# Where a decoder block's output and MLP weights are loaded: at the projections' end, or beside later gates

## The chip, the cores and the metric

The kernel runs on all 8 cores of one Trainium2 chip. Each core computes a quarter of the rows of one of the two sequences and writes its own part of the output. The metric is device time in microseconds (us) of the slowest core. The engines are PE (TensorE), ACT (ScalarE), DVE (VectorE), POOL (GpSimd) and SP (SyncE, here only an issuer of DMAs).

## The reference

A decoder block over `x` of 2 x 8192 x 1024 (f32). In short:

```
h = rms_norm(x); z = h @ w_in + b_in            # splits into latents, keys, queries, values, two gates
o_mla = causal attention, 8 heads of 96 (64 + 32 rotary), values 64
o_fox = causal attention, 8 heads of 64, with cumulative log forget gates
merged = sigmoid(ga) * (o_mla @ w_o_mla) + sigmoid(gb) * (o_fox @ w_o_fox)
x = x + rms_norm(merged @ w_out)
m = square(relu(rms_norm(x) @ w_ff1)) @ w_ff2   # 1024 -> 4096 -> 1024
x = x + rms_norm(m)
```

## The kernel before, in words

A core owns 2048 rows, in four tiles of 512, j = 0 to 3; it projects keys and values of all 8192 rows of its sequence. The attention of tile j goes over the first (j+1)/4 of the keys, so tile 3's is the longest. The program first projects; from early on the attention of tiles 0, 1, 2 is merged into the projections, step by step. Behind the projections the attention of tile 3 (`xs3`) is merged with the list `ps`: the gates of tiles 3 (second half), 2 and 1, tile 0's attention products, gates, output products and the MLP's first product, and so on.

A gate is `gate(j, oc)`, oc = 0 to 7: two products of 512 columns (one for each mixer), tanh on ACT into one of two buffers of `tg` (`gate_ev`), and for j > 0 a store of 512 KB to HBM, `sg_st`, issued by ACT (`SG<-tg`, L1541). The tanh of gate oc+2 waits for the store of gate oc (`tg_freed`). Tile 0's gates are used at once and not stored.

**Who decides on an order.** `make_plan` emits tasks with a planned time. `Plan.orders` then simulates the engines and DMA queues and writes down the order in which each engine takes its tasks. In this simulation a task is ready when what it waits for is over; tasks of one name keep their order, and a free engine takes, of the ready ones, the one with the smallest planned time. A POOL load whose name begins with w or f gets a `pace`: in the simulation it is not ready before the last PE product that was planned ahead of it. A pace is no wait in the program; the waits are those in the engines' functions:

```
        if eng == "pool" and name[0] in "wf" and is_dma(name) and self.last:
            self.pace[task] = self.last
```

**The loads at stake**, all issued by POOL in the order of its queue:
- `ho_ld(j)`: the rows of tile j, 1 MB. All wait until the projections are over. `ho_ld(0)` also waits for gate (2,7), whose rows it overwrites.
- `ot_ld(j, m)`: attention output of tile j and mixer m, 0.5 MB. Waits for the projections' end and for the store of that output; (1,0) also for tile 0's transposes.
- `wout_ld(kc)`, kc = 0 to 7: a block of `w_out`, 0.5 MB of f32 in HBM, converted to 256 KB of bf16 on the way. Waits for the projections' end; blocks 4 to 7 also for gate (1,7), whose rows lie in their place. The first output product of tile 0, `W(0, 0)`, waits for all eight.
- `ff1_ld(kc)`, kc = 0 to 7: a block of `w_ff1`, 2 MB of f32, 1 MB of bf16. Waits for the projections' end; block 3 also for gate (3,7), blocks 4 to 7 for gate (0,7).
- `xo_ld(0, 0)`: the residual rows, 0.5 MB, planned behind tile 0's products, waits for the projections' end only.
- `mg(j, oc)`: the sum of the two gated products (`mgT<-mtmp`, L2021), a POOL operation. `W(0, 0)` waits for `mg(0, 7)`.

Of the kernel before, what the change touches and what calls it, by code (L numbers as in the profile page):

```python
# [251 lines left out]
def make_plan():  # L252
    P = Plan()
# [189 lines left out]
    def pool_now(*task):  # L443
        return lambda: P.on("pool", 0, *task)
# [54 lines left out]
    def gate(j, oc):  # L499
        for mixer in range(2):  # L500
            gate_part(j, oc, mixer)
# [105 lines left out]
    def load_ot(j, m):  # L607
        P.on("pool", 0, "ot_ld", j, m)

    def oT(j, i):  # L610
        y(450, "oT", j, i)
        P.on("dve", 250, "oT_ev", j, i)
# [30 lines left out]
    def ot_steps(j):  # L643
        halves = [[(0.5, lambda i=i: oT(j, i)) for i in (2 * m, 2 * m + 1)] for m in range(2)]
        if j == 2:
            halves = [[(0.0, lambda m=m: load_ot(j, m))] + halves[m] for m in range(2)]
        return halves[0] + halves[1]

    def post_steps(j):
        if j:  # L650
            out = [(0.0, lambda oc=oc: P.on("pool", 0, "sg_ld", j, oc)) for oc in range(2)]
            out += [(1.9, lambda oc=oc: Yp(j, oc)) for oc in range(8)]
        else:
            out = [x for oc in range(8) for x in ((3.5, lambda oc=oc: gate(j, oc)), (1.9, lambda oc=oc: Yp(j, oc)))]
        for t in range(4):
            out.append((3.7, lambda t=t: W(j, t)))
            if t:
                out.append((0.6, lambda t=t: WB(j, t - 1)))
        out.append((0.6, lambda: WB(j, 3)))
        return out  # L660
# [19 lines left out]
        return out  # L680

    ps = [(0.0, lambda: P.on("pool", 0, "ho_ld", 2)), (0.0, lambda: P.on("pool", 0, "ho_ld", 1))]
    loads = [pool_now("wout_ld", 0), lambda: (pool_now("wout_ld", 1)(), pool_now("wout_ld", 2)(), pool_now("wout_ld", 3)())] + [pool_now("ff1_ld", i) for i in range(4)] + [pool_now("wout_ld", i) for i in range(4, 8)]
    for j in (3, 2, 1):
        for oc in range(4 if j == 3 else 0, 8):
            ps.append((3.5, lambda j=j, oc=oc: gate(j, oc)))
            if oc % 2:
                ps.append((0.0, loads.pop(0)))
            if j == 2 and oc in (0, 2, 4):
                ps.append((0.0, lambda m=((0, 0), (0, 1), (1, 1))[oc // 2]: load_ot(*m)))  # L690
    ps += ot_steps(0)
    first = post_steps(0)
    ps.append((0.0, lambda: load_ot(1, 0)))
    first[16:16] = [(0.0, lambda t=t: P.on("pool", 0, "xo_ld", 0, t)) for t in (0, 1, 2)]
    tail = ot_steps(1) + first[16:]
    for i in range(4):
        tail.insert(6 + 3 * i, (0.0, pool_now("ff1_ld", 4 + i)))
    ps += first[:16] + tail
    for j in (1, 2):
        steps = post_steps(j)  # L700
        steps = steps[:10] + (ot_steps(2) if j == 1 else []) + steps[10:]
# [135 lines left out]
def build_program(dbg=False):  # L837
    nc = bass.Bass("TRN2", target_bir_lowering=False)
    plan, ybank, first_users = make_plan()
    order = {e: plan.walk(e) for e in ENGINES}  # L840

# [1530 lines left out]
```

## Time and profile before

| | before |
|---|---|
| median of 3 runs | 2015.0 us (2014.06 to 2018.18) |
| the profiled execution | 2000.65 us; spans of the cores 1978.0 to 1999.0 us |
| PE busy | 1880.5 us (94%) |
| ACT busy | 1299.4 us (65%) |
| DVE, POOL busy | 775.2 us (39%), 466.8 us (23%) |
| the chain that ended last | PE 80%, DMA 6%, ACT 5% |

All rows are of the slowest core, core 0, where no other is named, and times count from its first instruction. PEclk is the mean granted clock of TensorE as a share of full speed. DMA is the mean busy share of the core's 16 DMA engines. A DMA row's duration is the time of issuing it; "to landing" is the time from its issue to its arrival. Transfers that convert show their written size in the profile (1024 KB for an MLP block), half of what they read.

### The profile page before, as it was taken

To read this page: it belongs to the slowest core of one execution; us is meant where nothing else is said; L and a number is where in the kernel's file an instruction comes from. 1 tells how busy PE (TensorE), PEld (TensorE's weight loads), DVE (VectorE), ACT (ScalarE), POOL (GpSimd) and SP (SyncE) were. 2 spreads that over 40 slices of the span, in tenths; PEclk is the share of its full clock that TensorE was granted. 3 is DMA by queue.
4 is the path that set the end of the run, shared out by engine and by line. 5 is a ranking of instruction groups with operands and counts; after the bars stand their busy time and mean duration, and the time that the engine had idled before them with its cause. 6 is when DMAs were issued, how large, how long until landed. Compare 5 with 4: busy or idle time off the path is not lost.

```text
span 1999.0 us, 50756 instructions; the slowest of 8 cores (1978.0 to 1999.0 us)
## 1 busy us (share of the span) xinstructions
PE 1880.5 (94%) x18534; PEld 1102.0 (55%) x18534; DVE 775.2 (39%) x1597; ACT 1299.4 (65%) x1840; POOL 466.8 (23%) x566
## 2 busy tenths in 40 slices
PE   4897998999999999999999989999999999999998
PEld 2454665566666666655555655565555554444443
DVE  4776766555646643300001242234333457111101
ACT  3664665788888888877899878887857742121221
POOL 8421111111011110110001122334454444121221
PEclk9998999999999999999999999999999999999999
DMA  6694675677546445687643495546655645464201
GB/s 152 190 252 144 203 205 158 182 191 217 161 117 183 148 134 148 157 248 185 175 133 103 115 216 155 152 131 164 180 150 152 170 131 169 158 211 142 70 1 63
DMA packets 136697, 315.43 MB, mean 158 GB/s; under 512 B 28716, under 2 KB 68551, under 8 KB 132616
## 3 DMA queue, kind: packets, MB, share of 16 engines
q1 hardware_dynamic: 109682, 218.79, 37.1%
q0 software_dynamic: 22112, 80.18, 17.3%
q10 hardware_dynamic: 4662, 13.22, 1.8%
q8 instruction: 155, 2.54, 0.5%
q14 instruction: 86, 0.70, 0.1%
HBM read 253.94 MB, written 96.40 MB: 175 GB/s over the span
## 4 chain that ended last, share of the span: by engine, by line
PE 80%; DMA 6%; ACT 5%; issue 3%; DVE 3%; POOL 1%; SPq 1%; ACTq 0%; DVEq 0%; POOLq 0%
PE yb L1167 24%; PE sp L1305 20%; PE oa L1328 11%; PE sp L1380 6%; ACT PT L1599 4%; PE sp L1167 4%; PE oa L1380 3%; PE yb L1380 3%; PE yb L1351 2%; DMA SG<-tg 2%; PE oa L1167 2%; PE yb L1194 1%; DMA KT<-KR 1%; DMA Vf<-vst 1%; DMA xo_t<-xo 1%
## 5 line engine op out<-in xcount | busy, mean ns | idle before, releaser
L1599 ACT ACTIVATE PT<-sp 128x1024 bf16<-128x1024 f32 x960 | 941.0, 1022 | 219.3 <-PE sp L1305 196.5
L1305 PE MATMUL sp<-QQ,KT 96*128 96x512 bf16 (+12 forms) x3328 | 637.4, 300 | 35.1 <-ACT PT L1599 20.1
L1328 PEld LDWEIGHTS oa<-VV,PT 128*128 128x128 bf16 x7680 | 357.1, 98 | 182.0 <-issue 6.2
L1328 PE MATMUL oa<-VV,PT 128*128 128x65 bf16 x7680 | 393.1, 194 | 0.8 <-issue 0.4
L1305 PEld LDWEIGHTS sp<-QQ,KT 96*128 96x128 bf16 (+1 forms) x3328 | 238.2, 98 | 173.4 <-issue 64.3
L1167 PE MATMUL yb<-h2T,wG 128*128 128x512 bf16 x544 | 139.5, 381 | 5.3 <-ACT tg L1581 5.3
L1989 POOL COPY hTo<-hT 128x256 bf16<-128x256 bf16 x64 | 56.1, 896 | 330.2 <-DVE hT L1455 290.4
L1167 PE MATMUL yb<-wfv,hT 128*128 128x512 bf16 x424 | 108.5, 389 | 6.1 <-DVE qmst L1455 3.2
L1599 ACT ACTIVATE PD<-sp 128x512 bf16<-128x512 f32 (+3 forms) x256 | 94.0, 443 | 17.1 <-PE sp L1310 13.4
L1799 DVE RECIPROCAL rd<-oa 128x4 f32<-128x4 f32 x64 | 11.5, 179 | 230.1 <-PE oa L1328 229.7
L1167 PE MATMUL yb<-hT,wfk 128*128 128x512 bf16 x376 | 91.0, 379 | 1.6 <-issue 0.8
L1901 POOL TENSOR_TENSOR ast<-rl 128x512 bf16<-128x512 bf16 x64 | 66.5, 1041 | 100.3 <-DVE rl L1846 100.2
L1846 DVE TENSOR_SCALAR rl<-yb 128x512 bf16<-128x512 f32 x64 | 44.1, 690 | 117.6 <-PE yb L1167 117.5
L1666 DVE SCALAR_TENSOR_TENSOR xn<-xt,stat,gbcA 128x1024 bf16<-128x1024 f32 x64 | 83.5, 1332 | 5.2 <-ACT stat L1506 5.2
L1820 DVE SCALAR_TENSOR_TENSOR mtmp<-tg,yb 128x512 f32<-128x512 f32 x56 | 38.2, 687 | 120.6 <-PE yb L1351 109.7
L2033 POOL TENSOR_TENSOR yo<-yo,x1l 128x1024 f32<-128x1024 f32 x15 | 35.2, 2348 | 179.6 <-DVE yo L1859 179.6
L1852 DVE TENSOR_TENSOR stat<-stat 128x1 f32<-128x1 f32 x16 | 2.5, 159 | 189.8 <-ACT junk L1617 189.8
L1167 PE MATMUL yb<-h2T,wff1a 128*128 128x512 bf16 x288 | 73.9, 379 | 0.5 <-DVE mtmp L1820 0.5
L1611 ACT ACTIVATE rl<-sp 128x512 bf16<-128x512 f32 x48 | 28.3, 597 | 70.1 <-PE sp L1167 63.1
L1167 PEld LDWEIGHTS yb<-h2T,wG 128*128 128x128 bf16 x544 | 46.1, 98 | 46.0 <-issue 7.0
L1711 DVE TENSOR_TENSOR vst<-yb,b_fv 128x512 bf16<-128x512 f32 x53 | 36.7, 693 | 77.6 <-PE yb L1167 77.6
L2021 POOL TENSOR_TENSOR mgT<-mtmp 128x512 bf16<-128x512 f32 x32 | 40.9, 1277 | 99.3 <-DVE mtmp L1820 98.9
(361 smaller groups left out, 2659.0 us busy)
## 6 DMA issues: line engine op xcount, KB each, us to landing
xt<-xb SPq DMA_DIRECT2D x64, 512.0 KB, 6.6
VV<-Vm SPq DMA_DIRECT2D x40, 526.0 KB, 5.3
VV<-Vf SPq DMA_DIRECT2D x40, 526.0 KB, 5.0
KT<-KTm SPq DMA_DIRECT2D x80, 256.0 KB
KT<-KTf SPq DMA_DIRECT2D x80, 256.0 KB
SG<-tg ACTq DMA_DIRECT2D x24, 512.0 KB, 5.1
tg<-SG POOLq DMA_DIRECT2D x24, 512.0 KB, 5.0
KT<-KR SPq DMA_DIRECT2D x80, 128.0 KB
```

What stands on the lines that cost most here:

```text
L1167: i = e.matmul(out, lhsT=lhsT(fc), rhs=rhs(fc), start=(fc == 0), stop=(fc == 7))
L1305: i = e.matmul(SP[sp][:, off:off + N], lhsT=KT[0:dk, n % NKV, (kb % 16) * 128:(kb % 16 + 1) * 128], rhs=QQ[0:dk, u % NQ, c0:c0 + N], start ...
L1328: i = e.matmul(OA[a][:, s * 65:(s + 1) * 65], lhsT=p128, rhs=VV[:, n // 2 % NVV, vo:vo + 65], start=new, stop=(last and blocks == 1))
L1351: i = e.matmul(yf(*task), lhsT=(wom, wof)[mixer][:, kc, oc * 128:(oc + 1) * 128], rhs=otm[:, mixer, kc, :], start=(kc == 0), stop=(kc == 3))
L1380: i = e.matmul(yf(*task), lhsT=aT[:, t, kc, :], rhs=w2(kc)[:, hf * 512:(hf + 1) * 512], start=(kc == 0), stop=(kc == 31))
L1599: i = e.activation(out=dst, in_=src, func=AF.Exp, scale=float(96 ** -0.5) if pr < 4 else 0.125)
L1666: e.scalar_tensor_tensor(out=xn[:, n % 2, :], in0=xt[:, n % 4, :], scalar=st_norm(n)[:, 2:3], in1=gbcA[:], op0=ALU.mult, op1=ALU.mult).the ...
L1820: e.scalar_tensor_tensor(out=mtmp[:, mixer, :], in0=tg[:, no % NTG, mixer, :], scalar=1.0, in1=yf("Y", j, oc, mixer), op0=ALU.add, op1=ALU ...
L1846: e.tensor_scalar(out=rl[:, oc % 2, :], in0=yf("FF1", j, oc), scalar1=0.0, scalar2=None, op0=ALU.max).then_inc(*signal(*task))
L1901: e.tensor_tensor(out=dst, in0=r4, in1=r4, op=ALU.mult).then_inc(*signal(*task))
L1989: e.tensor_copy(out=hTo[:, :, c * 128 + t * 32:c * 128 + (t + 1) * 32], in_=hT[:, p % 2, :, t * 128:t * 128 + 32]).then_inc(*signal(*task))
L2021: e.tensor_tensor(out=mgT[:, oc, :], in0=mtmp[:, 0, :], in1=mtmp[:, 1, :], op=ALU.add).then_inc(*signal(*task))
```

## The change

Only the lists of loads in `make_plan` change. Before, ten places behind odd gates of tiles 3, 2 and 1 hold in turn the output weight blocks 0; 1 to 3 together; the MLP blocks 0 to 3; output blocks 4 to 7. Afterwards output blocks 0, 1, 2 are planned behind gates (2,2), (2,4), (2,6), output block 3 behind (1,0), MLP blocks 0 to 3 behind (1,1), (1,3), (1,5), (1,7), and output blocks 4 to 7 between tile 0's gates and products. The three attention outputs (0,0), (0,1), (1,1) are planned behind gates (1,0), (1,2), (1,4) in place of (2,0), (2,2), (2,4). The waits in the engines' functions stay as they are.

```diff
-    loads = [pool_now("wout_ld", 0), lambda: (pool_now("wout_ld", 1)(), pool_now("wout_ld", 2)(), pool_now("wout_ld", 3)())] + [pool_now("ff1_ld", i) for i in range(4)] + [pool_now("wout_ld", i) for i in range(4, 8)]
+    loads = {(2, 2): ("wout_ld", 0), (2, 4): ("wout_ld", 1), (2, 6): ("wout_ld", 2), (1, 0): ("wout_ld", 3), (1, 1): ("ff1_ld", 0), (1, 3): ("ff1_ld", 1),
+             (1, 5): ("ff1_ld", 2), (1, 7): ("ff1_ld", 3)}
     for j in (3, 2, 1):
         for oc in range(4 if j == 3 else 0, 8):
             ps.append((3.5, lambda j=j, oc=oc: gate(j, oc)))
-            if oc % 2:
-                ps.append((0.0, loads.pop(0)))
-            if j == 2 and oc in (0, 2, 4):
+            if (j, oc) in loads:
+                ps.append((0.0, pool_now(*loads[j, oc])))
+            if j == 1 and oc in (0, 2, 4):
                 ps.append((0.0, lambda m=((0, 0), (0, 1), (1, 1))[oc // 2]: load_ot(*m)))
     ps += ot_steps(0)
     first = post_steps(0)
     ps.append((0.0, lambda: load_ot(1, 0)))
-    first[16:16] = [(0.0, lambda t=t: P.on("pool", 0, "xo_ld", 0, t)) for t in (0, 1, 2)]
-    tail = ot_steps(1) + first[16:]
+    for i in range(4):
+        first.insert(4 * i + 2, (0.0, pool_now("wout_ld", 4 + i)))
+    n0 = 20
+    first[n0:n0] = [(0.0, lambda t=t: P.on("pool", 0, "xo_ld", 0, t)) for t in (0, 1, 2)]
+    tail = ot_steps(1) + first[n0:]
     for i in range(4):
         tail.insert(6 + 3 * i, (0.0, pool_now("ff1_ld", 4 + i)))
-    ps += first[:16] + tail
+    ps += first[:n0] + tail
```

## Rows read from the trace of the kernel before

**Rows 1.** Windows: stretch; busy us (count) by engine; PEclk, DMA share, GB/s.
```profile
866.00:900.00 34.00, 29.76 (x260) 15.46 (x259) 0.00 (x0) 23.17 (x28) 0.48 (x1) 0.95 1.00 281
900.00:924.00 24.00, 20.67 (x226) 12.33 (x225) 0.00 (x0) 17.10 (x22) 0.00 (x0) 0.93 1.01 218
...
953.00:973.00 20.00, 17.36 (x159) 9.30 (x158) 0.00 (x0) 15.49 (x19) 1.06 (x2) 0.83 0.85 213
...
980.00:1020.00 40.00, 39.47 (x425) 22.87 (x421) 1.22 (x4) 35.04 (x46) 0.00 (x0) 1.00 0.40 136
```

**Rows 2.** Waits, 850 to 960: who waited for whom; total, times, longest.
```profile
ACT tg L1581 <- DMA SG<-tg: 10.0, 4, 2.9
```

**Rows 3.** Timeline of POOL: start, us, engine, line, operation, [idle before <- released by].
```profile
859.65 0.53 POOL L2042 DMA_DIRECT2D h2T<-HOS  x1 [19.37 <-issue]
860.16 0.54 POOL L2042 DMA_DIRECT2D wout<-HOS  x1
...
862.24 0.54 POOL L2072 DMA_DIRECT2D xo_t<-xo  x1
862.76 2.14 POOL L1959 DMA_DIRECT2D wout<-w_out  x4
864.84 1.64 POOL L1968 DMA_DIRECT2D wff1a<-w_ff  x3
953.47 0.53 POOL L2042 DMA_DIRECT2D h2T<-HOS  x1 [86.99 <-PE yb L1167]
953.99 0.55 POOL L1968 DMA_DIRECT2D wff1a<-w_ff  x1
1037.61 2.12 POOL L1959 DMA_DIRECT2D wout<-w_out  x4 [83.08 <-PE yb L1167]
```

**Rows 4.** By tile: the six gate stores issued from 863.0 to 912.7.
```profile
L1541 ACTq DMA_DIRECT2D SG<-tg x6: 326/327/328, 863.0 to 912.7; - x6
...
DMA to landing us min/median/max: 10.2/12.2/17.4
```

**Rows 5.** By tile: the output weight blocks issued from 862.8 to 864.3.
```profile
DMA to landing us min/median/max: 30.2/34.3/38.9
```

**Rows 6.** By tile: the MLP weight blocks issued from 864.8 to 865.9.
```profile
DMA to landing us min/median/max: 47.0/52.4/58.6
```

**Rows 7.** By tile: the twelve gate stores issued from 929.3 to 1035.4.
```profile
DMA to landing us min/median/max: 2.6/4.7/11.1
```

**Rows 8.** Timeline of ACT: gate evacuations and gate stores.
```profile
904.44 0.69 ACT L1581 ACTIVATE tg<-yb,colb 128x512 f32<-128x512 f32 x1 [2.81 <-DMA SG<-tg]
...
924.52 0.69 ACT L1581 ACTIVATE tg<-yb,colb 128x512 f32<-128x512 f32 x1 [1.51 <-DMA SG<-tg]
...
961.50 0.33 ACTq L1541 DMA_DIRECT2D SG<-tg  x1
...
974.15 0.33 ACTq L1541 DMA_DIRECT2D SG<-tg  x1
...
980.07 0.33 ACTq L1541 DMA_DIRECT2D SG<-tg  x1
984.23 0.69 ACT L1581 ACTIVATE tg<-yb,colb 128x512 f32<-128x512 f32 x1
...
990.72 0.33 ACTq L1541 DMA_DIRECT2D SG<-tg  x1
991.51 1.44 ACT L1581 ACTIVATE tg<-yb,colb 128x512 f32<-128x512 f32 x2
...
1001.68 0.69 ACT L1581 ACTIVATE tg<-yb,colb 128x512 f32<-128x512 f32 x1
```

**Rows 9.** Timeline of POOL: the fifth and the eighth sum of tile 0.
```profile
1102.35 1.27 POOL L2021 TENSOR_TENSOR mgT<-mtmp 128x512 bf16<-128x512 f32 x1 [11.04 <-DVE mtmp L1820]
...
1138.00 1.26 POOL L2021 TENSOR_TENSOR mgT<-mtmp 128x512 bf16<-128x512 f32 x1 [10.20 <-DVE mtmp L1820]
```

**Rows 10.** By tile: key loads of the rotary heads issued from 950 to 1050.
```profile
L2197 SPq DMA_DIRECT2D KT<-KTm x4: 450/452/463, 1024.7 to 1046.1; - x4
```

**Rows 11.** Waits, 1140 to 1220.
```profile
PE sp L1305 <- DMA KT<-KR: 4.1, 2, 2.5
```

**Rows 12.** Waits of core 1, 845 to 950.
```profile
ACT tg L1581 <- DMA SG<-tg: 12.2, 2, 8.7
```

## The prediction

> **What bounds the kernel now.** I read the page first: TensorE (PE) is busy for 94% of the span and ScalarE (ACT) for 65%, and the chain that ended last is PE for 80% of the span and DMA for 6%. So time can only be won where PE stands still. The windows view of the stretch in which the moved loads run shows where that is. Between 866 and 900 us PE is busy 29.76 of 34 us, between 900 and 924 us 20.67 of 24, with a granted clock of 0.95 and 0.93 and the 16 DMA engines fully taken (share 1.00 and 1.01). In the quiet stretch from 980 to 1020 PE is busy 39.47 of 40 us at clock 1.00 with a DMA share of 0.40 [rows 1]. The waits view names the cause: ACT waits 10.0 us in four waits for `SG<-tg`, the store of a finished gate from one of the two `tg` buffers; the next gate but one wants that buffer back [rows 2]. ACT works in order, so the exponentials of the attention stand behind such a wait, and PE stands behind them. A gate store lands after 10.2 to 17.4 us, median 12.2, among the six issued in the burst [rows 4].
>
> The burst itself is in the POOL timeline [rows 3]. When the projections end (859.65) POOL issues, one right after another: the rows of tile 2 and tile 1 (1 MB each), three attention outputs (0.5 MB each), the residual row block (0.5 MB), four blocks of the output weight (0.5 MB each of f32 source) and three blocks of the first MLP weight (2 MB each of source). Then it waits 86.99 us for the last gate of tile 2, issues tile 0's rows and the fourth MLP block, and waits again to 1037.61 for the last gate of tile 1.
>
> **What the change moves, and what it can't.** Planned places are not waits. `pace` delays a load only inside the planner's simulation, which yields the order of each queue; on the chip POOL stops only at a `wait_ge`. The trace shows both halves of this: the residual load `xo_t<-xo` is planned behind tile 0's products, hundreds of us later, yet went out at 862.24, ahead of the output weight, because it has nothing to wait for, and seven weight blocks planned beside five different gates went out within 4 us [rows 3]. So I go through POOL's order.
>
> The three attention outputs carry no pace (their names begin with o) and need only stores of long ago; I expect them where they are, in the burst, whatever gate they are written beside. Output weight blocks 0, 1, 2 are planned at gates (2,2), (2,4), (2,6), ahead of the load of tile 0's rows, which really waits for gate (2,7). Nothing on POOL is ahead of them that waits, so they still go out at about 863. Block 3 and the MLP blocks 0 to 3 are planned at gates (1,0) to (1,7), so they stand behind that one waiting load. They go out together when it is released, at about 954, because MLP blocks 0 to 3 have no wait of their own that is still open. Hence the change takes one output weight block and three MLP blocks out of the burst at 863 and puts them into the one at 954.
>
> **The gain in the first burst.** The four output weight blocks land between 862.8+30.2 = 893.0 and 864.3+38.9 = 903.2, so 3.4 us apart [rows 3, 5]; the third MLP block lands at 865.9+58.6 = 924.5, so each took (924.5-903.2)/3 = 7.1 us [rows 3, 6]. The queue then is empty at about 903.2-3.4 = 900 instead of 924.5. The third and fourth gate wait (2.81 and 1.51 us, 4.3 us together, [rows 8]) go. On PE that is the idle time of 900 to 924, 3.33 us, less the 0.3 us that a quiet stretch of that length has (0.53 in 40), so 3.0 us, and its clock of 0.93, worth 24 x 0.07 = 1.7 us: 4.7 us in all [rows 1]. Stores outside the burst take a median of 4.7 us [rows 7], so nothing else is late there at once.
>
> **The cost in the second burst.** Now it holds 1 MB and one MLP block, and 953 to 973 has a DMA share of 0.85 [rows 1]. It grows by 3.4 + 3 x 7.1 = 24.7 us, to about 997. The price is bounded by two readings. At the rate of 900 to 924 it is 4.7 x 24.7/24 = 4.8 us. By the slack of the gates that stand there: a store is issued at 974.15, 980.07 and 990.72, and its buffer is wanted at 984.23, 991.51 and 1001.68, that is 10.1, 11.4 and 11.0 us later [rows 8]. With the burst's median of 12.2 us they are late by 2.1, 0.8 and 1.2 us, 4.1 us of ACT waits; at the same ratio of PE idle to ACT wait as in the first burst (3.0 to 4.3) this is 2.9 us, and with the same loss of clock (1.7) 4.6 us. The lower end is nothing (if stores land within 10 us); the upper is in the rivals. I take 4.6, since the stores and the queue beside them are the same as in the rows.
>
> The row shows that a gate store's landing doesn't fall while the queue beside it empties (the six, spread over 50 us in which the queue went from 12 MB to one block, range from 10.2 to 17.4 us, and gate waits still end at 904.44 and 924.52, [rows 4, 8]). The Trainium skill says why this may be: on the page DMA: Bandwidth & Descriptors, section Queues, rings and completion order, each DMA engine takes turns between the queues that have work, a packet from each. By that rule a store is slowed as long as POOL's queue holds anything, however much, and moving bytes from one burst to another returns exactly what it took: a sum of 0.
>
> **The rest costs nothing that I can find.** Output weight blocks 4 to 7 leave the group of four at 1037.61 and go out one by one between the sums `mgT` of tile 0. An issue is 0.53 us of POOL, which stands idle 10.20 and 11.04 us before the two sums shown [rows 3, 9]. Block 7 follows the fifth sum (1102.35) and has until the first output product, which waits for the eighth (1138.00): 35 us, against landings of 30.2 to 38.9 us in the full burst and far less outside it. If that cover went, PE would wait some 4 us. The attention loads of SP's queue run beside the second burst. The first load of tile 3's keys is issued at 1024.7, 27 us after the burst's end [rows 10]. A late one costs up to 4.1 us, as it does at 1171 [rows 11], where the later MLP blocks 4 to 7 are unchanged.
>
> Sum: -4.7 + 4.6 = -0.1 us on the profiled execution's 2000.65 us. The runs' median is 2015.0, so 0.7% longer than that execution; by proportion the forecast is 2014.9.
>
> **Rivals.** *The second burst is cheap.* The stores of tile 1 have 10.1 to 11.4 us of room [rows 8], and if they land in 10 us no gate waits: -4.7 us, 2010.2. For it speaks that the store at 961.50, beside the present second burst, brought no wait to the gate that reuses its buffer [rows 8]; against it that this burst was short. *The loads really spread out.* If the order on POOL held waits between the loads, both bursts would thin: also the idle time of 866 to 900, 4.24-0.45 = 3.8 us and 1.7 us of clock, would go, -10.2 us in all, 2004.7. Against it stands that POOL's order after 954 has no open wait before 1037 [rows 3]. *Slower.* In the second burst ACT is fuller, 35.04 of 40 us from 980 to 1020 against 17.10 of 24 from 900 to 924 [rows 1], so exponentials behind a gate wait can't be caught up. Core 1 shows what one store can do: two waits, one of 8.7 us [rows 12]. With one such wait beside tile 1, unabsorbed, plus 1.7 us of clock, the cost is 10.4 and the net +5.7 us, 2020.7. It decides from a store that lands after 15 us or more, 4 us beyond the slack; one of six did. *The change doesn't do what it says* is for the attention outputs and for output weight blocks 0 to 2 my forecast itself.
>
> **Chances and range.** My forecast (within 0.2%, about 4 us, which is what a measurement can tell from no change): 0.44. Cheap second burst 0.25, spread 0.08: faster together 0.33. Slower 0.23. The planner's new order also shifts attention steps against gates by a few places, which I can't price; it widens each case by some 2 us. The range of 8 in 10 reaches from 2004 (the spread case and a little) to 2023 (the slower case with that width).
>
> **What the new profile would show.** POOL issues output weight blocks 0 to 2 but no MLP block within the first burst, and block 3 with four MLP blocks right behind tile 0's rows at about 950. The DMA share falls from about 1.0 at 900 instead of 924 and stays near 1.0 until about 997. Waits for `SG<-tg` shrink to about 6 us before 940 and appear with about 4 us between 955 and 1005. The attention outputs still go out at 860. I am wrong if MLP blocks go out singly, if tile 1's gates don't wait at all, or if key loads are waited for before 1100.

## The result, and the profile after

The changed kernel takes 2030.15 us (median of 5 runs) against 2015.0 us; the ratio is 1.0074, 95% interval 1.0059 to 1.0089. It is slower by 0.7%, outside the forecast's range. In two of the five executions four cores ran at a mean granted clock of 0.82 to 0.89, which made 2183 and 2282 us; the ratio leaves such executions out. The page of the changed kernel, its head, the TensorE row and the chain that ended last:

```profile
span 2028.2 us, 50755 instructions; the slowest of 8 cores (1989.5 to 2028.2 us)
...
PE 1910.8 (94%) x18534; PEld 1114.8 (55%) x18534; DVE 773.7 (38%) x1597; ACT 1298.5 (64%) x1840; POOL 467.2 (23%) x566
...
PE 80%; ACT 7%; DMA 4%; issue 3%; DVE 3%; POOL 1%; ACTq 0%; DVEq 0%; SPq 0%; POOLq 0%
```

The same number of matmuls runs, ACT does the same work, and in the chain ACT has grown from 5% to 7% while DMA has shrunk from 6% to 4%. This points to added exponentials rather than to added transfers, though each per cent here stands for some 20 us and the two chains are of different cores.

POOL's timeline of the changed kernel (core 3, the slowest), where [rows 3] stand for before:

```profile
872.96 0.53 POOL L2046 DMA_DIRECT2D h2T<-HOS  x1 [19.68 <-issue]
873.48 0.54 POOL L2046 DMA_DIRECT2D wout<-HOS  x1
...
875.55 0.54 POOL L2076 DMA_DIRECT2D xo_t<-xo  x1
876.07 1.61 POOL L1963 DMA_DIRECT2D wout<-w_out  x3
961.91 0.53 POOL L2046 DMA_DIRECT2D h2T<-HOS  x1 [84.23 <-PE yb L1171]
962.43 0.55 POOL L1963 DMA_DIRECT2D wout<-w_out  x1
962.95 2.14 POOL L1972 DMA_DIRECT2D wff1a<-w_ff  x4
1106.98 0.53 POOL L2059 DMA_DIRECT2D otu<-OD  x1 [141.89 <-PE yb L1347]
```

This is the order that was forecast: three output weight blocks stay in the first burst, the fourth and four MLP blocks go out together behind tile 0's rows, and nothing is spread. But POOL then waits 141.89 us for tile 0's transposes. From tile 0's rows to its first sum `mgT` the cores now take 157.3 us (median), where before they took 99.3: 58 us more. Most of this isn't lost time, since some 50 attention steps that used to come later now run in this stretch, as the orders below show.

ACT's timeline of the changed kernel, core 3, shows what fills it:

```profile
961.94 17.24 ACT L1603 ACTIVATE PT<-sp 128x1024 bf16<-128x1024 f32 x18 [0.24 <-PE sp L1309]
...
980.61 0.71 ACT L1585 ACTIVATE tg<-yb,colb 128x512 f32<-128x512 f32 x1
...
1065.83 0.68 ACT L1585 ACTIVATE tg<-yb,colb 128x512 f32<-128x512 f32 x1
1066.45 22.05 ACT L1603 ACTIVATE PT<-sp 128x1024 bf16<-128x1024 f32 x23
1088.69 14.42 ACT L1603 ACTIVATE PT<-sp 128x1024 bf16<-128x1024 f32 x15 [0.19 <-PE oa L1332]
1103.17 1.43 ACT L1603 ACTIVATE PD<-sp 128x512 bf16<-128x512 f32 x4
1104.45 0.71 ACT L1585 ACTIVATE tg<-yb,colb 128x512 f32<-128x512 f32 x1
```

From 1066.45 to 1104.45 ACT does nothing but exponentials of attention, 38 full ones of 0.96 us each and one diagonal group, and the last gate's evacuation stands behind them. The windows view of core 3 (columns as in [rows 1]: PE, its weight loads, DVE, ACT, POOL, then granted clock, DMA share and GB/s) shows what that does to PE, and what the second burst does:

```profile
873.00:913.00 40.00, 36.00 (x326) 19.05 (x324) 0.61 (x2) 27.70 (x35) 4.68 (x9) 0.91 0.94 271
913.00:962.00 49.00, 48.27 (x536) 28.74 (x535) 1.22 (x4) 43.06 (x56) 0.09 (x1) 1.00 0.40 122
...
985.00:1008.00 23.00, 15.56 (x147) 8.54 (x144) 0.61 (x2) 11.75 (x17) 0.00 (x0) 0.80 1.00 219
...
1064.00:1107.00 43.00, 37.90 (x489) 24.50 (x488) 1.43 (x4) 42.42 (x48) 0.02 (x1) 1.00 0.38 106
1107.00:1207.00 100.00, 99.95 (x1117) 59.46 (x1116) 16.07 (x28) 87.99 (x106) 14.52 (x17) 1.00 0.42 108
```

Three things are to be seen. After the shorter first burst PE is nearly full (48.27 of 49 us). From 1064 to 1107 ACT is full (42.42 of 43) and PE idles 5.1 us, at a quiet DMA share of 0.38. And from 985 to 1008, in the second burst, PE stands for a third of the time and its granted clock falls to 0.80. The waits of core 3 from 930 to 1110 name what PE lacked there, values (`VV`) and keys (`KT`):

```profile
PE oa L1332 <- DMA VV<-Vf: 4.0, 1, 4.0
PE sp L1309 <- DMA KT<-KFX: 3.5, 1, 3.5
```

Before, no core waited for a key or value between 845 and 1110; now every core waits once to three times, 3.7 to 9.6 us in all. Three value loads issued from 962.1 to 989.2 landed after 11.6 to 21.9 us, and two gate stores in the burst after 14.4 and 18.6 (before, up to 17.4 in the first burst, [rows 4]):

```profile
L2215 SPq DMA_DIRECT2D VV<-Vf x3: 343/347/348, 962.1 to 989.2; - x3
...
DMA to landing us min/median/max: 11.6/16.8/21.9
```

**Where the order comes from.** The lists of tasks in the two programs, taken in PE's order, are the same up to gate (1,0); behind it 825 of PE's 3355 places differ, while SP's order is the same throughout. Steps of attention ahead of a task in PE's order:

```
task            before  changed
gate (2,7)        557     557
gate (1,0)        569     582
gate (1,7)        624     637
oT (0,3)          628     680
Y (0,7)           707     758
FF1 (0,0)         800     843
FF1 (0,31)        953     953
```

An attention step is one group of scores, its exponential and its product with the values. The planner's simulation takes, on ACT, the ready task with the smallest planned time. Attention runs behind its plan there, so its exponentials carry older times than a gate's evacuation, and the evacuation goes only into a gap in which no exponential is ready. In the changed kernel the simulated evacuation of gate (1,7,1) comes at 1036.0 in place of 982.5: its planned time is 972.1, and 40 exponentials with planned times from 856.0 to 910.1 go ahead of it. Which gaps there are depends on the whole simulated run, and the moved weight loads changed it; if only the attention outputs are moved in the lists, the planner gives exactly the orders of before for PE. Counting attention steps behind gate (3,7) that stand in rows of eight or more with no other product completed between, the kernel before has 93 and the changed one 151. I call such rows stretches.

### The profile page after: what moved, and what is told of

Same layout as the page of the kernel before. It is cut to its first block, busy times and chain, and to the rows that moved or that the text cites. A ratio compares the mean times of both kernels' runs of the same rounds, so it can differ in the third digit from the quotient of the medians.

```text
span 2028.2 us, 50755 instructions; the slowest of 8 cores (1989.5 to 2028.2 us)
## 1 busy us (share of the span) xinstructions
PE 1910.8 (94%) x18534; PEld 1114.8 (55%) x18534; DVE 773.7 (38%) x1597; ACT 1298.5 (64%) x1840; POOL 467.2 (23%) x566
## 4 chain that ended last, share of the span: by engine, by line
PE 80%; ACT 7%; DMA 4%; issue 3%; DVE 3%; POOL 1%; ACTq 0%; DVEq 0%; SPq 0%; POOLq 0%
PE yb L1171 25%; PE sp L1309 19%; PE oa L1332 10%; ACT PT L1603 6%; PE sp L1384 5%; PE sp L1171 5%; PE oa L1384 3%; PE yb L1384 3%; PE yb L1355 2%; PE oa L1171 2%; DMA KT<-KFX 1%; DMA SG<-tg 1%; PE yb L1198 1%; POOL x1t L2030 1%; PE sp L1314 1%
## 5 line engine op out<-in xcount | busy, mean ns | idle before, releaser
L1171 PEld LDWEIGHTS yb<-wfv,hT 128*128 128x128 bf16 x424 | 38.7, 103 | 45.5 <-issue 21.7
```

Of the source, the lines that this page charges most:

```text
L1171: i = e.matmul(out, lhsT=lhsT(fc), rhs=rhs(fc), start=(fc == 0), stop=(fc == 7))
```

## The experiments

Whole times vary by some 15 us with what happens in the projections, whose orders are those of before in every run but the two smooth orders and their variants with waits. So beside the ratio, each run is read by its **tail**: from POOL's issue of tile 1's rows (`wout<-HOS`, the projections' end) to the core's last instruction, median of the eight cores of the profiled execution. Before: 1132.7 (1128.3 to 1138.8); changed: 1146.6 (1139.9 to 1154.7), so 13.9 us of tail for 15 us of the medians.

A tail is read from one execution, and its cores differ by 10 us or so. The last column checks it over all executions that the ratio uses: it takes the cores with a mean granted clock of 0.985 or more, and gives the median of their spans less that of the kernel before, run beside it (1989.0, 1990.3 and 1987.7 us in three series of runs; the changed kernel, 12 cores, against 1989.0).

| run | order of PE, ACT, DVE | POOL's loads | ratio (95%) | tail, us | cores at 0.985 or more, us |
|---|---|---|---|---|---|
| before | before, 93 steps in stretches | before | 1 | 1132.7 | 0 |
| e1 | before | changed | 1.0039 (1.0008 to 1.0069) | 1130.6 | +0.8 |
| e10 | before | changed, real waits | 0.9945 (0.9927 to 0.9963) | 1124.9 | -6.5 |
| e2 | changed, 151 | before | 1.0082 (1.0056 to 1.0107) | 1140.4 | +11.3 |
| changed | changed | changed | 1.0074 (1.0059 to 1.0089) | 1146.6 | +10.5 |
| e5 | changed | changed, real waits | 1.0015 (1.0002 to 1.0029) | 1135.5 | +2.7 |
| e9 | changed, one stretch cut, 124 | changed | 1.0049 (1.0035 to 1.0063) | 1141.5 | +9.1 |
| e7 | more stretches, 223 | before | 1.0123 (1.0109 to 1.0137) | 1157.3 | +25.3 |
| e3 | smooth, 30 | before | 0.9888 (0.9862 to 0.9915) | 1122.2 | -16.2 |
| e8 | smooth | before, real waits | 0.9889 (0.9872 to 0.9905) | 1116.4 | -22.9 |
| e4 | smooth | changed | 0.9857 (0.9826 to 0.9888) | 1118.5 | -21.2 |
| e6 | smooth | changed, real waits | 0.9865 (0.9843 to 0.9888) | 1111.0 | -28.5 |

**e1: POOL's order alone.** Behind the planner, POOL's loads are put where the changed kernel has them:

```diff
         order.update(plan.orders(needs))
+        put(("xo_ld", 0, 0), *[("wout_ld", i) for i in range(3)])
+        put(("ho_ld", 0), ("wout_ld", 3), *[("ff1_ld", i) for i in range(4)])
+        put(("ot_ld", 1, 0), ("wout_ld", 4))
+        for i, m in ((5, 1), (6, 2), (7, 4)):
+            put(("mg", 0, m), ("wout_ld", i))
```

> The kernel before with only POOL's queue order changed to that of the changed kernel (output weight blocks 0 to 2 behind the residual rows, block 3 and MLP blocks 0 to 3 behind the load of tile 0's rows, blocks 4 to 7 between tile 0's sums); PE, ACT, DVE and SP keep the order of before. Theory O, the loss of some 14 us comes from the new order of attention steps and gates on PE and ACT: the loss is gone, 2015 us within 4 us, gates of tile 1 begin and end as before. Theory D, the loss comes from the moved transfers themselves: it stays, 2026 to 2030 us.

The tail is 1130.6, 2.1 us shorter than before's, less than the cores differ among themselves. The whole time misses the 4 us that were expected at most: the ratio, 1.0039, stands for some 8 us, and its interval lies above 1. The spans say where this comes from. In e1's executions 32 of 96 cores had a mean granted clock below 0.985, in those of the kernel before 12 of 128; the other cores took 1989.8 and 1989.0 us. The orders up to the projections' end are the same, and that is where the clock of such cores is low (see the last section). So the move by itself is worth nothing that can be told from zero, and the loss of 15 us isn't there. The two bursts behave much as the forecast had them (medians of the cores): from the projections' end to tile 0's rows (one shorter burst) 87.0 us against 92.4, from there to tile 0's first sum (one longer burst) 105.9 against 99.3, and both together 191.2 against 192.3. The waits of core 1 from 845 to 940, and then from 940 to 1020, show the store waits in both bursts now:

```profile
ACT tg L1581 <- DMA SG<-tg: 6.1, 2, 3.8
...
ACT tg L1581 <- DMA SG<-tg: 9.6, 2, 6.9
```

No core waits for a key or a value. So the moved transfers by themselves aren't the loss.

**e2: the new order alone.**

```diff
         order.update(plan.orders(needs))
+        put(("xo_ld", 0, 0), *[("wout_ld", i) for i in range(4)], *[("ff1_ld", i) for i in range(3)])
+        put(("ho_ld", 0), ("ff1_ld", 3), *[("wout_ld", i) for i in range(4, 8)])
```

> The changed kernel with only POOL's loads put back where the kernel before issues them; PE, ACT and DVE keep the new order with its long stretches of attention alone. Theory O: 58 more attention steps lie in stretches of eight and more without another product between them, at some 0.26 us of idle PE each 15 us, so 2024 to 2030 us; if the waits of PE for keys and values near 985 us need both the stretch and the burst beside it, they vanish and the lower end holds. Theory D: 2015 us within 4 us.

The tail is 1140.4: the order alone costs 7.7 us, 0.13 us for each of the 58 steps more in stretches, half of the 0.26 expected. The last column has 11.3 us for it, 0.19 a step. The ratio, 1.0082, stands for 2031.5 us, just above the 2024 to 2030 expected, and overlaps the changed kernel's. No core waits for keys or values, though the same stretch begins at the same point, beside a burst of one MLP block in place of four. The same three value loads of core 3 that were late in the changed kernel land here after 3.9 to 12.7 us:

```profile
L2215 SPq DMA_DIRECT2D VV<-Vf x3: 343/346/348, 950.2 to 977.1; - x3
...
DMA to landing us min/median/max: 3.9/4.8/12.7
```

On core 3 the long stretch looks as in the changed kernel, PE idle 5.1 us of 41 (windows):

```profile
1040.00:1081.00 41.00, 35.87 (x462) 22.96 (x461) 0.69 (x1) 40.73 (x46) 2.12 (x4) 1.00 0.53 133
```

So -2.1 us for POOL's order and +7.7 us for the others' give 5.6, and both together give 13.9. The 8.3 us between would be an interaction, and rows for one are there: the waits for `VV` and `KT`, 3.7 to 9.6 us a core, that only the pair has. But what it costs in the end isn't shown: in the last column the new order alone (+11.3) costs as much as the whole change (+10.5), and so it does in the ratios.

**e5: the changed kernel with real waits.**

```diff
                     if kc >= 4:
                         pool.wait_ge(*done("gate", 0, 7, 1))
+                    if kc in {0: (1, 1), 1: (1, 3), 2: (1, 5), 3: (1, 7)}:
+                        pool.wait_ge(*done("gate", *{0: (1, 1), 1: (1, 3), 2: (1, 5), 3: (1, 7)}[kc], 1))
```

and likewise for output weight blocks 0 to 3 on gates (2,2), (2,4), (2,6), (1,0). All orders are those of the changed kernel.

> The changed kernel, its engine orders untouched, with a wait on the chip for each of output weight blocks 0 to 3 and MLP blocks 0 to 3 on the gate beside which the change plans it. Theory O with the interaction (a long stretch of attention uses up keys and values fast, and the 9.5 MB burst beside it makes them late): PE's waits for VV and KT near 985 us, 4 to 10 us on each core, vanish, and from the projections' end to the program's end it takes 1136 to 1141 us in place of 1146.6 (median of cores). Rival, the lateness comes from SP's queue or from the stretch alone: the waits stay and it takes 1145 to 1149 us.

The MLP blocks now go out one by one (POOL's timeline, core 5):

```profile
982.42 0.53 POOL L1976 DMA_DIRECT2D wff1a<-w_ff  x1 [7.67 <-PE yb L1171]
997.50 0.53 POOL L1976 DMA_DIRECT2D wff1a<-w_ff  x1 [14.55 <-PE yb L1171]
1023.62 0.53 POOL L1976 DMA_DIRECT2D wff1a<-w_ff  x1 [25.59 <-PE yb L1171]
1039.34 0.53 POOL L1976 DMA_DIRECT2D wff1a<-w_ff  x1 [15.20 <-PE yb L1171]
```

PE's waits for keys and values are gone on all eight cores, gate stores are waited for 1.9 to 4.9 us, and the tail is 1135.5, 11.1 us shorter, a little beyond the lower end expected (7.8 us by the last column). SP's order and the stretches are unchanged, so the keys and values were late because of the burst beside them. Not all of the 11.1 us is theirs: e10 below gains 5.7 us by the same waits in an order in which no key or value is late.

**e10: before's order with the same waits.** The edit is e1's and e5's together; the waits are added behind the planner, so that the orders stay before's.

> e1_only_pool (the orders of before, POOL's loads as in the change) with real waits of output weight blocks 0 to 3 and MLP blocks 0 to 3 on the gates beside which the change plans them: what the change says, done on the chip, without its new order. ACT's waits for gate stores fall from 7.8 to 15.7 us per core to under 5, and from the projections' end it takes 1130.6 less some 6 us, 1123 to 1127. If spreading brings nothing in itself (e5's gain was all from keys and values): 1129 to 1132.

The tail is 1124.9, 5.7 us below e1, and the ratio 0.9945. This is what the change's words say, done on the chip: it gains 7.8 us of tail, 6.5 by the last column. Gate stores are still waited for 3.2 to 7.9 us; that they would fall under 5 on every core was too hopeful.

**e3 and e4: a smooth order.** The only edit is in the planner's DMA rate; e3 has it in the kernel before, e4 in the changed one:

```diff
-                    queue[e] += [(KB[task[0]] / parts * 4.4, None)] * (parts - 1) + [(KB[task[0]] / parts * 4.4, task)]
+                    queue[e] += [(KB[task[0]] / parts * 3.4, None)] * (parts - 1) + [(KB[task[0]] / parts * 3.4, task)]
```

> The kernel before, its planner given 3.4 ns in place of 4.4 ns per KB of DMA, which changes nothing but the orders of the queues: 30 attention steps lie in stretches of eight and more behind the projections, in place of 93 (151 in the changed kernel). Theory O: 63 fewer at some 0.26 us of idle PE each give 16 us back, 1999 us, 1992 to 2006. Theory D, order doesn't matter: 2015 us.

> The changed kernel with the same 3.4 ns in its planner. PE, ACT, DVE and SP then have exactly the order of e3_smooth_before, and only POOL's loads stand in the other places, so the pair shows what the move itself is worth. Theory O: within 4 us of e3_smooth_before, as the forecast's sum said, 1999 us. Theory D: 10 us or more above it.

With 30 steps in stretches in place of 93 the tail is 1122.2, 10.5 us shorter (0.17 a step; 16 were expected at 0.26), and whole times are 1.1% below before's, some 22 us. The projections, whose order this edit changes too, ended 4.5 us sooner (851.1 against 855.6), and the two make 15.0 of the 16.2 us in the last column; the rest of the 22 goes with the low clock of some cores of the kernel before, which none of e3's had. The edit changes more than stretches (ACT also takes 11 evacuations from DVE), so e3 by itself doesn't show what a stretch costs. In e4 all orders but POOL's are the same as in e3, and the change is worth -3.7 us of tail, -5.0 by the last column, not +13.9; the ratios are 6 us apart, a little more gain than the 4 us expected at most. That is the cleanest answer to what the move itself does.

**e6 and e8: the smooth order with real waits** at the changed kernel's places (e6) and at the places where the kernel before plans the loads (e8).

> e4_smooth_after with the same waits on the chip, its orders untouched. If the bursts still cost something in a smooth order: ACT's waits for the gate stores, 12.7 to 17.5 us per core in e4, fall to 5 us or less, and the stretch from the projections' end falls from 1118.5 to 1108 to 1114 us (1972 us in all). Rival, the loads' bytes cost the same wherever they stand: within 3 us of e4.

> e3_smooth_before with a wait on the chip for each of the eight loads on the gate beside which the kernel before plans it (tile 3's and tile 2's gates), orders untouched. If bursts cost: ACT's waits for gate stores, 14.9 to 18.7 us in e3, halve, and the 1122.2 us from the projections' end fall to 1112 to 1118; against e6 it stays some 2 us longer, since tile 2's gates carry both the first burst and the MLP blocks. Rival, bytes cost the same wherever they stand: within 3 us of e3.

e6 has a tail of 1111.0, 7.5 us below e4 and 21.7 below before; e8 has 1116.4, 5.8 below e3. The waits of e3's core 0 and then of e6's core 4, 845 to 1110:

```profile
ACT tg L1581 <- DMA SG<-tg: 18.6, 5, 7.2
```

```profile
ACT tg L1585 <- DMA SG<-tg: 7.8, 5, 3.3
```

They fell to 5.4 to 9.6 us per core in e6, not to 5; in e8, where the MLP blocks run beside tile 2's gates, they fell only from 14.9 to 18.7 to 11.4 to 16.6, not by half, and e6 is ahead by 5.4 us rather than 2. The ratios of e4 and e6 can't be told apart; by the tail and the last column e6 is the best kernel of this study.

**e7: more stretches.** The kernel before with an edit that reaches only the planner:

```diff
-        ahead = 100000 if eng == "act" and name.endswith("_rs") else 0
+        ahead = 100000 if eng == "act" and name.endswith("_rs") else 5000 if name == "gate_ev" else 0
```

> The kernel before, its planner told to prefer a gate's evacuation by 5 us of planned time on ACT; only queue orders change. 223 attention steps lie in stretches of eight and more behind the projections, in place of 93. Theory O at the price that e2_only_order shows (7.7 us for 58 steps, 0.13 each): 17 us longer from the projections' end, 1150 us (1144 to 1158); at the first price of 0.26 it would be 1166. If the count of such steps isn't what matters: within 4 us of before's 1132.7.

The tail is 1157.3, near the upper end expected: 24.6 us for 130 steps, 0.19 each, part of it values that came late once (PE waits 1.4 to 4.6 us on each core; here core 0, 845 to 1110):

```profile
PE oa L1328 <- DMA VV<-Vf: 4.6, 1, 4.6
```

Meant as a preference for evacuations, it made more stretches, not fewer; their count foretold the loss, its intention didn't.

**e9: one stretch cut** in the changed kernel, by preferring only the evacuations of gate (1,7):

```diff
-        ahead = 100000 if eng == "act" and name.endswith("_rs") else 0
+        ahead = 100000 if eng == "act" and (name.endswith("_rs") or task[:3] == ("gate_ev", 1, 7)) else 0
```

> The changed kernel, its planner told to prefer only the evacuations of the last gate of tile 1 on ACT. The orders of POOL and SP stay as in the changed kernel, and the first two stretches of attention alone (23 and 15 steps) too; the third, of 40 steps between two transposes of tile 0, falls apart, and 124 in place of 151 steps lie in stretches of eight and more. Theory O at 0.13 to 0.19 us a step (e2_only_order, e7_more_stretches): 3.5 to 5 us less from the projections' end than the changed kernel's 1146.6, so 1141 to 1144, with PE's waits for keys and values beside the second burst unchanged. If the length of stretches isn't the cause: 1146 to 1149.

The tail is 1141.5, where expected, and the waits for keys and values are still there, 3.9 to 8.3 us a core. But the cores range from 1134.1 to 1147.7 and overlap the changed kernel's, so this run by itself supports the account and doesn't prove it.

## Why the prediction was wrong, point by point

- **What bounds the kernel, and what POOL can and can't do.** Right: paces don't reach the chip, attention outputs and output blocks 0 to 2 stayed in the first burst, output block 3 and the MLP blocks 0 to 3 went out as one burst behind tile 0's rows.
- **The gain in the first burst, forecast 4.7 us.** Right in size: e1 shows 5.4.
- **The cost in the second burst, forecast 4.6 us.** Near in size where the order is before's: e1 shows 6.6. The sum of the two, -0.1, stands against -2.1 (e1) and -3.7 (e4) of tail, +0.8 and -5.0 in the last column. The Trainium skill's rule of turns between queues (DMA: Bandwidth & Descriptors, section Queues, rings and completion order) gave 0; e1's two bursts together, 191.2 against 192.3 us, agree with it to about a microsecond, though they don't test the rule itself.
- **"it widens each case by some 2 us", of the planner's new order.** This is the step that failed. I had written that attention steps shift against gates "by a few places"; they shift by up to 52 (628 to 680 ahead of the last transpose), and evacuations starve behind them. Alone this costs 7.7 us of tail (e2; 11.3 by the last column), beside the changed loads 16.0 (1146.6 against e1's 1130.6; 9.7 by the last column). I had read how `Plan.orders` picks by planned time among ready tasks and used it for POOL, but not for ACT, where it decides.
- **"The attention loads of SP's queue run beside the second burst."** Failed with it: the prediction looked only at the first load of tile 3's keys, 27 us clear of the burst, and gave no term to the loads of tile 2's last heads, which run beside it. In the new order 18 attention steps run in a row just as the burst begins; they use up the loaded keys and values faster than the loads arrive. The waits are 3.7 to 9.6 us a core, gone with a smaller burst (e2), with a spread one (e5) and with the order of before (e1). The prediction named key loads waited for before 1100 as a sign of being wrong, and it came.
- **The slower rival.** That the kernel came out slower, as it allowed, is luck: its mechanism, a single gate store of 15 us or more, wasn't the cause. One store did take 18.6 us, but ACT's waits for stores were 1.0 to 6.5 us a core, less than before (7.9 to 12.2).
- **The spread rival** was rightly set aside for this change, and its worth is now measured: -7.8 us of tail in e10, where 10.2 was worked out.

What stays open: which single simulated landing tipped the planner wasn't tried. The price of a step in a stretch is 0.13 us (e2) or 0.19 (e7) by the tails, and 0.19 in both by the last column, so the difference may be that of single executions. And how much of the loss is late keys and values isn't settled, since tail (8.3 us) and last column (nothing) disagree.

## What to carry to other kernels

Where a program's order is computed from a simulation, an edit to one queue can rewrite the others: compare the orders of all engines first, and price the rows of one kind of work that saturate an engine on their own. A planned time is no wait; what must not be issued early needs a wait on the chip, and here that alone was worth 6 to 11 us of tail (e10, e8, e6, e5), 6.7 to 7.8 by the last column. To learn what a move is worth, hold every other engine's order fixed.

## What the hardware showed that I hadn't expected

The same burst of loads makes keys and values late or not by what runs beside it: with before's order no core waited for one (e1), beside a stretch of attention alone every core did, 3.7 to 9.6 us. By the tails the same move of loads is worth -2.1 us in the one order and +6.2 (1146.6 against 1140.4) in the other; by the last column it is near nothing in both. And the projections, the same instructions in the same order, ended at 849.6 to 858.5 us on four cores and at 873.5 to 877.6 on the other four of one execution. The windows from 100 to 200 us of core 0 and then of core 3 of the changed kernel differ in the granted clock:

```profile
100.00:200.00 100.00, 84.86 (x700) 51.76 (x700) 66.69 (x161) 51.97 (x113) 20.80 (x38) 0.93 0.68 192
...
100.00:200.00 100.00, 87.67 (x555) 47.94 (x554) 58.14 (x136) 44.89 (x99) 16.17 (x30) 0.79 0.67 177
```

In these 100 us the one core shows 700 matmuls and the other 555. Such a core decides the whole time, since the slowest counts: some 20 us, more than the whole effect sought. The kernel before has such cores too (a mean clock of 0.975 to 0.979 over the whole span in 12 of 128), so they don't come with the edit. It is why the tails are read here.
